# Moving the samples' state updates of a retention layer out of the head loop and beside the output products

## The chip, the cores and the metric
The kernel is one launch on one core of a Trainium2 chip. The metric is the device time in microseconds (us) of that launch, as the median of several runs. TensorE multiplies matrices, VectorE and ScalarE work element by element, GpSimd (POOL) and SyncE (SP) mostly issue transfers here.

## The reference
A two-layer decoder step for a prompt group (512 tokens) and a sample group (8 samples of 4 tokens, 32 columns), model width 2048, all in float32. Layer 0 has sliding-window attention and gated linear attention. Layer 1, with which this case deals, is multi-scale retention: 8 heads with key width 256 and value width 512. For each sample and head there is a state S of 256 x 512 (512 KB; 64 states, 33.6 MB), which comes in as `state_ret` and goes out updated:

```python
inner = jnp.exp((i + 1.0)[:, None] * log_gamma[None, :])[None, :, :, None]
o = jnp.einsum('bhqs,bshe->bqhe', a, v) + inner * jnp.einsum('bqhd,bhde->bqhe', q, s)
k_dec = k * jnp.exp((c - 1.0 - i)[:, None] * log_gamma[None, :])[None, :, :, None]
s_new = jnp.exp(c * log_gamma)[None, :, None, None] * s + jnp.einsum('bshd,bshe->bhde', k_dec, v)
```

The old state is needed twice: for the outputs o of the samples' queries, and for s_new, the decayed state plus the product of 4 decayed keys and 4 values. After the retention the heads are normed, gated and go through an output projection of 4096 x 2048, then a gated residual.

## The kernel before
Activations lie transposed, features on partitions, 544 columns (512 prompt, 32 sample), in two halves of 272. Projections multiply in three passes (high part by high part, high by low, low by high), so that a tile of 128 output features is 2 halves x 16 k-tiles x 3 = 96 matmuls. ScalarE makes the high part of a weight tile (`split_hi`), VectorE the low part (`split_lo`).

**The retention cores** (PE lines 2459 to 2627) run head by head. For each head h TensorE transposes values and keys (`values_transposed`, `keys_turned`), takes the scores (`head_scores`, L2509), the prompt's new state (`head_state`, L2522), the prompt outputs in four quarters (`head_output`, L2571), and the samples' outputs (`sample_outputs`, L2532 and L2536, with the 8 old states, in quarters of the array by columns). Between these stand the samples' state updates: `state_update(h, b)` (L2560), one pair of matmuls for each of the 8 samples. Its operands are stacks of 96 rows, made by ScalarE (`stacks`, L1245) and VectorE (`stacks_low`): values high, low, high and keys high, high, low of all 32 sample rows, masked for one sample by VectorE (`key_mask`, L1910). VectorE adds the product to the decayed state in place (`state_updated`, L1916). GpSimd then stores the state, waits until the store of the sample before has landed, and loads that buffer with the next head's state (L736 to L752). All 8 states of a head are in SBUF (`SB`, four in the upper half of the raw-weight buffer `W_raw`, four in `work`). SyncE's queue loads the heads' queries, keys, values and gates, and stores the gated outputs (`mixed_odd`).

**The output products** follow: `out_product(1)` and `out_product(2)` are the two halves of the 4096 rows, 16 tiles each; the sum goes through DRAM (`resid`) from the first to the second. Tiles 0 and 1 of the first are interleaved (`first_tiles`, L2595); from tile 2 on TensorE runs tile after tile (`product`, L2004). `product` takes a list `between` of four calls: at the middle and the end of the first half, and of the second half. In the second product it puts the transposing of the finished tile there. Per tile VectorE splits the next weights, evicts both halves with the gate and the residual (L1741, L1746), and raises `wy` when the tile is done. GpSimd waits for `wy`, then loads the residual of the tile after the next (L675) and stores the tile (L681 in the first product). SyncE loads weight tile n as soon as tile n - 2 has been split (L390, 1 MB), and after tile 7 of the first product the other half of the mixed rows (L550, 4.4 MB). Each engine's instructions run in the order written; each queue too.

Of the kernel before, what the change touches and what calls it, by code (L numbers as in the profile page):

```python
# [7 lines left out]
ALU = mybir.AluOpType  # L8
# [72 lines left out]
def shape_constants():  # L81
# [43 lines left out]
    c["ret"] = ret  # L125
    c["sel"] = (i[:, None] % 32 == np.arange(32)[None, :]).astype(np.float32)
# [3 lines left out]
def build(nc, I, O, C):  # L130
    ctx = ExitStack()
    with ctx:
# [61 lines left out]
        proj_d = dram("projected_odd", (HC, 12, 128, T))  # L194
        rel_d = dram("rel_rows", (HA, 384))
# [58 lines left out]
        ost = u(2760, 2, 5, 128)  # L254
# [22 lines left out]
        def w_raw(i, kh):  # L277
# [17 lines left out]
        KS = U[0:3 * NS, 2780:3036]  # L295
        r1 = u(3036, T)
        smp1 = u(4160, NS)
# [3 lines left out]
        VS, KM = STK[0:3 * NS, 0:512], STK[0:3 * NS, 512:768]  # L301
# [13 lines left out]
                 "p_raw0 p_raw1 p_hi p_lo p_free p_sum p_r p_c11 p_ev "  # L315
# [69 lines left out]
        def _(sp):  # L385
# [99 lines left out]

            def mixed_in(q):
# [13 lines left out]
            for h in range(HC):  # L500
# [4 lines left out]
                if n < HC:  # L505
# [7 lines left out]
                    if h == 0:  # L513
                        for j in range(3):
                            sp.wait_ge(p_st[j], B_st[j] + 16 * (NP // 3))
                        sp.wait_ge(s["p_rot"], B["p_rot"] + 2 * HC)
                    else:
                        sp.wait_ge(s["c_upv"], B["c_upv"] + 16 * h)
                    table_in(n)
                else:  # L520
# [3 lines left out]
                    mixed_in(0)  # L524
                state_out(h, 0)
# [19 lines left out]
            out_product(N_WA, woo[:, 0:KT, :], 1, 4)  # L545
            sp.wait_ge(s["nl"], 4 * KT)
            for j in range(2):
                sp.wait_ge(c_m[j], 32 * (HC // 2))
            for q in range(4):
                sp.dma_start(R3[:, 4 * q:4 * q + 4], mix_d[KT + 4 * q:KT + 4 * q + 4].rearrange("k p t -> p k t")).then_inc(raw[q], 16)  # L550
            out_product(N_WA, woo[:, 0:KT, :], 4)
            out_product(N_WB, woo[:, KT:2 * KT, :])
# [3 lines left out]
        def _(pool):  # L556
# [115 lines left out]
            def out_product(w, src, dst):  # L672
# [17 lines left out]
                if w == 1:  # L690
# [14 lines left out]
                with pool.Fori(0, KT // 2 - 1) as m:  # L705
                    steps(m)
                for j in range(2):
                    store(KT // 2 - 1, j)

# [34 lines left out]
            for h in range(HC):  # L744
                for b in range(NB):
                    pool.wait_ge(s["c_upv"], B["c_upv"] + 16 * h + 2 * b + 2)
                    pool.dma_start(O[9][0][b, h].rearrange("(k p) e -> p k e", p=128), SB[b]).then_inc(sst[b], 16)
                    if h < HC - 1 and b >= 1:
                        pool.wait_ge(sst[b - 1], 16 * h + 16)
                        load_state(h + 1, b - 1)  # L750
                if h < HC - 1:
                    pool.wait_ge(sst[NB - 1], 16 * h + 16)  # L752
                    load_state(h + 1, NB - 1)
# [20 lines left out]
        def _(act):  # L774
# [339 lines left out]
            def out_product(w, base):  # L1114
# [6 lines left out]

                def tiles(m, first=False, last=False):
                    for j in range(2):
# [4 lines left out]
                        if w == 2 and not (first and j == 0):  # L1128
                            rows_out(m * 2 + (j - 1), 1 - j)
                        if w == 0:  # L1130
# [5 lines left out]
                with act.Fori(1, KT // 2 - 1) as m:  # L1136
                    tiles(m)
# [107 lines left out]
            def stacks(h):  # L1245
                act.wait_ge(s["c_up"], B["c_up"] + 16 * h)
                act.wait_ge(s["c_cta"], B["c_cta"] + 3 * h + 3)
                act.wait_ge(s["c_kta"], B["c_kta"] + 5 * h + 5)
                for g in (0, 2):
                    A(VS[NS * g:NS * g + NS], CTs[0:NS], ACT.Copy).then_inc(s["c_vs"], 1)  # L1250
                for g in (0, 1):
                    A(KS[NS * g:NS * g + NS], KTKs[0:NS], ACT.Copy).then_inc(s["c_vs"], 1)
                A(KM[0:NS], KTKs[0:NS], ACT.Copy).then_inc(s["c_vs"], 1)
# [25 lines left out]
            def sample_rows(h):  # L1279
                act.wait_ge(s["c_so"], B["c_so"] + h + 1)  # L1280
# [8 lines left out]
            def squares(h):  # L1289
                act.wait_ge(s["c_coe"], B["c_coe"] + h + 1)  # L1290
                act.wait_ge(s["c_oe"], B["c_oe"] + 4 * h + 4)
                if h == HC - 1:
                    for b in range(3):
                        act.wait_ge(sst[b], 16 * HC)
# [6 lines left out]
            for h in range(HC):  # L1301
                final = h == HC - 1
                stacks(h)
# [16 lines left out]
                if not final:  # L1320
                    values_out(h + 1)
# [17 lines left out]
        def _(dve):  # L1339
# [377 lines left out]
            def out_product(w, base, l):  # L1717

                if w == 2:
                    for j in range(2):  # L1720
                        dve.wait_ge(yst_s[j], 256)
                def tiles(m, first=False, last=False):
                    for j in range(2):
# [11 lines left out]
                        link(V.tensor_copy(eps[:, 6:7], gp))  # L1735
                        if w == 1:
# [4 lines left out]
                        STT(y[:, 0:HALF], acc[:, 0, 0:HALF], eps[:, 6:7], resb[:, j, 0:HALF], ALU.mult, ALU.add).then_inc(s["ev"], 1)  # L1741
                        if w == 1 and last and j == 1:
# [17 lines left out]
                with dve.Fori(1, KT // 2 - 1) as m:  # L1760
                    link.loop(m - 1, 4)
                    tiles(m)
                    link.end(KT // 2 - 2)
# [139 lines left out]
            def stacks_low(h):  # L1903
                dve.wait_ge(s["c_vs"], B["c_vs"] + 5 * h + 5)
                dve.wait_ge(s["c_km"], B["c_km"] + 8 * h)
                link(TT(VS[NS:2 * NS], CTs[0:NS], VS[0:NS].bitcast(F32), ALU.subtract))
# [758 lines left out]
```

## Time and profile before
| | |
|---|---|
| median of 3 runs | 2823.62 us (2823.11 to 2835.96) |
| the profiled execution | 2828.82 us, its span 2827.2 us |
| TensorE busy | 2701.7 us (96%), weight loads beside it 2492.8 us |
| VectorE / ScalarE busy | 1560.1 us (55%) / 1036.5 us (37%) |
| mean granted TensorE clock | 0.981 of full speed |
| DMA | 496.34 MB, 176 GB/s over the span |

The span is from the first to the last instruction of one execution; the profiled execution's own time is taken beside it. Busy times are shares of the span, over stages with different limits.

### The profile page before, as it was taken

The page shows a single profiled execution, that of the slowest core. Times are in us where ns is not written, and L with a number is a line of the kernel's source. Part 1 is how long each engine was busy: PE and PEld are TensorE (multiplying, and loading weights), DVE is VectorE, ACT ScalarE, POOL GpSimd, SP SyncE. Part 2 cuts the span into 40 slices and gives each one's busy share as a digit, 9 for nine tenths or more (in the row PEclk, how much of TensorE's full clock was granted, in tenths as well). Part 3 has the DMA queues.
Part 4 walks back from the last instruction along what each step waited for, and adds up shares of the span by engine and source line. Part 5 has one row for each costly group of instructions (what it writes and reads, how often), then busy time and mean ns, then how long its engine had stood idle before and what let it go on. Part 6 is the DMA issues. An engine that isn't in the chain of part 4 may idle for free.

```text
span 2827.2 us, 50658 instructions
## 1 busy us (share of the span) xinstructions
PE 2701.7 (96%) x21190; PEld 2492.8 (88%) x21190; DVE 1560.1 (55%) x2213; ACT 1036.5 (37%) x1450; POOL 236.9 (8%) x365
## 2 busy tenths in 40 slices
PE   4799999999999998999999999999999999899998
PEld 3589998898899998999999999999985555899998
DVE  3345453233235337868777777868766667533331
ACT  3255554323323226433433434333334445212121
POOL 1020000000000000000000000000013232100111
PEclk8899999999999999999999999999999999999999
DMA  9984434666673442443443443443469999664442
GB/s 321 337 249 127 134 107 137 194 211 198 192 221 114 134 134 72 129 144 114 125 141 114 135 130 115 129 135 114 129 206 346 377 352 357 205 195 128 137 121 64
DMA packets 550782, 496.34 MB, mean 176 GB/s; under 512 B 13151, under 2 KB 492917, under 8 KB 550016
## 3 DMA queue, kind: packets, MB, share of 16 engines
q1 hardware_dynamic: 510368, 351.48, 42.1%
q0 software_dynamic: 40064, 141.73, 14.1%
q8 instruction: 168, 2.75, 0.4%
q14 instruction: 38, 0.31, 0.0%
q10 hardware_dynamic: 144, 0.07, 0.0%
HBM read 397.10 MB, written 99.25 MB: 176 GB/s over the span
## 4 chain that ended last, share of the span: by engine, by line
PE 86%; DMA 6%; DVE 5%; issue 2%; ACT 1%; POOL 0%; SPq 0%; ACTq 0%; DVEq 0%; POOLq 0%
PE PJ L2004 36%; PE PJ L2455 24%; PE AD L2455 10%; DMA W_raw<-in_ada_w_even 3%; PE AD L2023 2%; PE X L2522 2%; PE X L1986 1%; PE X L2536 1%; PE PJ L2369 1%; DVE W_raw L1916 1%; PE X L2509 1%; PE X L2023 1%; DMA out<-W_raw 1%; DMA W_raw<-in_w_in_even 1%; DVE work L1916 1%
## 5 line engine op out<-in xcount | busy, mean ns | idle before, releaser
L2004 PE MATMUL PJ<-act_hi,W_hi 128*128 128x272 f32 x2720 | 796.3, 293 | 0.5 <-DVE work L1741 0.4
L2004 PE MATMUL PJ<-act_hi,W_lo 128*128 128x272 f32 x2720 | 784.5, 288 | 0.0
L2004 PE MATMUL PJ<-act_lo,W_hi 128*128 128x272 f32 x2720 | 784.1, 288 | 0.0
L2004 PEld LDWEIGHTS PJ<-act_hi,W_hi 128*128 128x128 f32 x2720 | 513.3, 189 | 21.2 <-issue 19.3
L2004 PEld LDWEIGHTS PJ<-act_lo,W_hi 128*128 128x128 f32 x2720 | 513.4, 189 | 0.4
L2004 PEld LDWEIGHTS PJ<-act_hi,W_lo 128*128 128x128 f32 x2720 | 512.2, 188 | 0.0
L1348 DVE TENSOR_TENSOR W_lo<-W_raw,W_hi 128x2048 fp32r<-128x2048 f32 x89 | 203.9, 2291 | 239.0 <-ACT W_hi L790 238.2
L2455 PE MATMUL PJ<-act_hi,W_lo 128*128 128x272 f32 x1104 | 319.5, 289 | 0.0
L2455 PE MATMUL PJ<-act_hi,W_hi 128*128 128x272 f32 x1104 | 317.6, 288 | 0.4 <-DVE W_lo L1804 0.4
L2455 PE MATMUL PJ<-act_lo,W_hi 128*128 128x272 f32 x1104 | 317.9, 288 | 0.0
L1189 ACT ACTIVATE W_hi<-W_raw 128x1024 fp32r<-128x1024 f32 x184 | 190.3, 1058 | 326.1 <-PE AD L2455 223.0
L790 ACT ACTIVATE W_hi<-W_raw 128x2048 fp32r<-128x2048 f32 x89 | 169.9, 1910 | 286.1 <-PE PJ L2004 239.0
L1804 DVE TENSOR_TENSOR W_lo<-W_raw,W_hi 128x1024 fp32r<-128x1024 f32 x184 | 220.5, 1219 | 16.9 <-ACT W_hi L1189 16.9
L2455 PE MATMUL PJ<-mixed_act_hi,W_lo 128*128 128x272 f32 x736 | 213.6, 290 | 0.0
L2455 PE MATMUL PJ<-mixed_act_hi,W_hi 128*128 128x272 f32 x736 | 212.3, 288 | 0.0
L2455 PE MATMUL PJ<-mixed_act_lo,W_hi 128*128 128x272 f32 x736 | 211.0, 287 | 0.0
L2455 PEld LDWEIGHTS PJ<-act_hi,W_hi 128*128 128x128 f32 x1104 | 207.8, 188 | 0.6 <-DVE W_lo L1804 0.6
L2455 PEld LDWEIGHTS PJ<-act_lo,W_hi 128*128 128x128 f32 x1104 | 207.8, 188 | 0.0
L2455 PEld LDWEIGHTS PJ<-act_hi,W_lo 128*128 128x128 f32 x1104 | 207.6, 188 | 0.0
L1189 ACT ACTIVATE W_hi<-act_odd 128x1024 fp32r<-128x1024 f32 x138 | 145.3, 1053 | 165.0 <-DVE act_odd L1792 165.0
L1804 DVE TENSOR_TENSOR W_lo<-act_odd,W_hi 128x1024 fp32r<-128x1024 f32 x138 | 167.9, 1217 | 0.0
L2455 PEld LDWEIGHTS PJ<-mixed_act_lo,W_hi 128*128 128x128 f32 x736 | 138.8, 189 | 0.0
(494 smaller groups left out, 4688.7 us busy)
## 6 DMA issues: line engine op xcount, KB each, us to landing
W_raw<-in_w_in_odd SPq DMA_DIRECT2D x96, 1024.0 KB, 6.1
W_raw<-in_ada_w_even SPq DMA_DIRECT2D x24, 2048.0 KB, 9.9
W_raw<-in_ada_w_odd SPq DMA_DIRECT2D x24, 2048.0 KB, 8.4
W_raw<-in_w_in_even SPq DMA_DIRECT2D x40, 1024.0 KB, 11.2
W_raw<-in_w_out_odd SPq DMA_DIRECT2D x32, 1024.0 KB, 6.3
projected_odd<-act_odd POOLq DMA_DIRECT2D x48, 544.0 KB, 4.2
W_raw<-in_w_out_even SPq DMA_DIRECT2D x16, 1024.0 KB, 6.2
W_raw<-in_state_ret POOLq DMA_DIRECT2D x32, 512.0 KB, 7.6
```

The source lines that it names most:

```text
L790: A(WH[:, par], first_raw if isinstance(n, int) and n < 2 else slot[par], ACT.Copy).then_inc(s["hi"], 1)
L1189: A(w_hi(pos), w_src[pos], ACT.Copy).then_inc(s["p_hi"], 1)
L1348: TT(WL[:, par], raw_w, WH[:, par].bitcast(F32), ALU.subtract).then_inc(s["lo"], 1)
L1804: TT(w_lo(pos), w_src[pos], w_hi(pos).bitcast(F32), ALU.subtract).then_inc(s["p_lo"], 1)
L1916: STT(SB[b][:, kk], SB[b][:, kk], RTt[h % 2][:, T + NS + NB + 4:T + NS + NB + 5], bank, ALU.mult, ALU.add).then_inc(s["c_upv"], 1)
L1986: return nc.tensor.transpose(out, in_, ident[0:rows, 0:rows])
L2004: last = mm(PJ[:, c, 0:HALF], w[:, par, k], x[:, k, c * HALF:(c + 1) * HALF], start=(k == 0 and a == 0), stop=(k == KT - 1 and a == 2))
L2023: last = mm(bank[g:g + 32, 0:256], cs[:, 9 * k:9 * k + 32], w[:, k], start=(k < 4), stop=(k >= KT - 4), tile_position=(0, g))
L2369: last = mm(PJ[:, c, 0:HALF], w[:, par, k], x[:, k, c * HALF:(c + 1) * HALF], start=(k == 0 and a == 0), stop=(k == KT - 1 and a == 2))
L2455: last = mm(unit_bank[pos][:, 0:HALF], w[:, k], x[:, k], start=(pos in (0, 1, 4) and k == 0 and a == 0), stop=(k == 7 and a == 2), skip_gr ...
L2509: last = mm(out, q[:, 2 + kk, 128 * t:128 * t + 128], q[:, kk, 128 * t:SEQ], start=(kk == 0), stop=(kk == 1))
L2522: last = mm(X[:, kk, :], KTK[:, t, 128 * kk:128 * kk + 128], CT[:, t], start=(t == 0), stop=(t == 3))
```

## The change
`state_update`, `stacks`, `stacks_low`, `key_mask` and `state_updated` leave the cores. There each head only splits its 32 sample rows of values and keys (32 x 768) into a high part (`rows_hi`, ScalarE) and a low part (`rows_lo`, VectorE), and SyncE stores them to DRAM in three stacked versions (`rows_out`, five transfers). GpSimd loads the next head's states as soon as the head's sample outputs have read them; the cores store no state.

In the output products 16 steps x follow, each for four states (head x // 2, samples 0 to 3 or 4 to 7); steps 0 to 13 run in tiles 2 to 15 of the first product, steps 14 and 15 in tiles 2 to 5 of the second, half a step to a tile. For each step SyncE loads the 12 rows of each of four samples to partitions 0, 32, 64 and 96 (`step_rows`), ScalarE rounds them (`step_rows_rounded`), GpSimd loads the four states a second time (`step_states`), TensorE makes four products of 12 rows into four PSUM banks for each half of the key width (`updates`, through `between`), VectorE adds them to the decayed states (`updated`), and GpSimd stores them (`states_beside`). The loops over tiles are written out in these two products. Constants of the decay come from a new table `g4`. The final head's squares no longer wait for state stores.

```diff
+        def step_at(x):
+            return x + 2 if x < 14 else 18 + 2 * (x - 14)
...
+            def rows_out(h):
+                sp.wait_ge(s["c_km"], B["c_km"] + 2 * h + 2)
+                sp.dma_start(kv_d[h, 0], KVh.bitcast(F32)).then_inc(s["kv_out"], 16)
...
+            def step_rows(x):
+                sp.wait_ge(s["kv_out"], 80 * HC)
+                sp.wait_ge(s["c_km"], B["c_km"] + 2 * HC + 1)
+                sp.wait_ge(s["c_vs"], B["c_vs"] + 2 * HC + x)
+                for g in range(4):
+                    b = 4 * (x % 2) + g
+                    sp.dma_start(KVf[32 * g:32 * g + 12, :], kv_d[x // 2, :, 4 * b:4 * b + 4, :]).then_inc(s["sk_ld"], 16)
...
+                load(N_WA + n, (N_WA + n) % 2, w)
+                if 3 <= n < 18:
+                    step_rows(n - 3)
...
-                    pool.wait_ge(s["c_upv"], B["c_upv"] + 16 * (HC - 1))
...
+                if w == 1:
+                    pool.wait_ge(s["c_ms"], B["c_ms"] + HC)
+                    step_states(0)
+                    pool.wait_ge(s["c_so"], B["c_so"] + 2 * HC)
+                    step_states(1)
 
                 def steps(m):
                     for j in range(2):
                         wait_for(s["wy"], m * 2 + (16 * w + j + 1))
                         load(m + 1, j)
                         store(m, j)
+                        if w > 0:
+                            states_beside(16 * w + m * 2 + j - 16)
...
+            def step_states(x):
+                h, b0 = x // 2, 4 * (x % 2)
+                for b in range(b0, b0 + 4):
+                    if h > 0:
+                        pool.wait_ge(sst[b], 16 * h)
+                    pool.dma_start(SB[b], I["state_ret"][0][b, h].rearrange("(k p) e -> p k e", p=128)).then_inc(sld[b], 16)
+
+            def states_beside(n):
+                for x in range(16):
+                    if n == step_at(x) + (1 if x < 14 else 2):
+                        h, b0 = x // 2, 4 * (x % 2)
+                        pool.wait_ge(s["c_upv"], B["c_upv"] + 8 * x + 8)
+                        for b in range(b0, b0 + 4):
+                            pool.dma_start(O[9][0][b, h].rearrange("(k p) e -> p k e", p=128), SB[b]).then_inc(sst[b], 16)
+                        if x + 2 < 16:
+                            step_states(x + 2)
...
-            for h in range(HC):
+            for h in range(HC - 1):
                 for b in range(NB):
-                    pool.wait_ge(s["c_upv"], B["c_upv"] + 16 * h + 2 * b + 2)
-                    pool.dma_start(O[9][0][b, h].rearrange("(k p) e -> p k e", p=128), SB[b]).then_inc(sst[b], 16)
-                    if h < HC - 1 and b >= 1:
-                        pool.wait_ge(sst[b - 1], 16 * h + 16)
-                        load_state(h + 1, b - 1)
...
+                    if b % 4 == 0:
+                        pool.wait_ge(s["c_so"], B["c_so"] + 2 * h + b // 4 + 1)
+                    load_state(h + 1, b)
...
+                def step_rows_rounded(n):
+                    for x in range(16):
+                        if n == step_at(x) - 1:
+                            act.wait_ge(s["sk_ld"], 64 * (x + 1))
+                            act.wait_ge(s["c_up"], B["c_up"] + 8 * x)
...
+                            A(STK[:, :], KVf, ACT.Copy).then_inc(s["c_vs"], 1)
...
+                def updated(n, half):
+                    for x in range(16):
+                        if n in ((step_at(x),) if x < 14 else (step_at(x), step_at(x) + 1)):
+                            kk = half if x < 14 else n - step_at(x)
+                            for g in range(4) if x < 14 else (2 * half, 2 * half + 1):
+                                b = 4 * (x % 2) + g
+                                dve.wait_ge(s["c_up"], B["c_up"] + 8 * x + 4 * kk + g + 1)
+                                bank = X[:, g, :] if x < 14 else (X[:, 4, :], AD[:, :])[g % 2]
+                                STT(SB[b][:, kk], SB[b][:, kk], g4[:, x // 2:x // 2 + 1], bank,
+                                    ALU.mult, ALU.add).then_inc(s["c_upv"], 1)
...
+                        if w > 0:
+                            updated(n - N_WA, 0)
...
                         STT(y[:, 0:HALF], acc[:, 0, 0:HALF], eps[:, 6:7], resb[:, j, 0:HALF], ALU.mult, ALU.add).then_inc(s["ev"], 1)
+                        if w > 0:
+                            updated(n - N_WA, 1)
...
+                def updates(n, half):
+                    for x in range(16):
+                        if n in ((step_at(x),) if x < 14 else (step_at(x), step_at(x) + 1)):
+                            kk = half if x < 14 else n - step_at(x)
+                            pe.wait_ge(s["c_vs"], B["c_vs"] + 2 * HC + x + 1)
+                            for g in range(4) if x < 14 else (2 * half, 2 * half + 1):
+                                pe.wait_ge(sld[4 * (x % 2) + g], B_sld[4 * (x % 2) + g] + 16 * (HC + x // 2 + 1))
...
+                                r = slice(32 * g, 32 * g + 12)
+                                mm(bank, STK[r, 512 + 128 * kk:640 + 128 * kk], STK[r, 0:512], start=True, stop=True)\
+                                    .then_inc(s["c_up"], 1)
+
                 def beside(r, j):
-                    return [lambda: transposed(r, j)] + [lambda: None] * 3 if w == 2 else ()
+                    n = r + 1 + KT * (w - 1)
...
+                    if w == 1:
+                        return [lambda: updates(n, 0), lambda: None, lambda: updates(n, 1), lambda: None]
...
-                state_update(h, 0)
                 for e in range(3):
                     head_output(h, e)
-                    state_update(h, e + 1)
```

## Rows read from the trace of the kernel before

**Rows 1.** Stretches: length, busy us (count) of each engine, TensorE's clock, DMA share, GB/s.
```profile
2112.00:2418.00 306.00, 286.20 (x1319) 167.53 (x1317) 209.05 (x398) 140.01 (x219) 89.25 (x123) 0.98 0.97 352
2441.00:2610.00 169.00, 169.00 (x1350) 168.94 (x1348) 56.89 (x92) 32.19 (x24) 14.62 (x27) 1.00 0.56 165
...
2615.00:2700.00 85.00, 84.59 (x678) 84.33 (x677) 27.12 (x43) 16.64 (x20) 11.73 (x20) 1.00 0.48 133
```

**Rows 2.** Chain of waits, retention cores to output product: start, duration, what.
```profile
2115.30 1.01 PE X L2532 x2
...
2379.98 1.01 PE X L2532 x2
...
2418.94 0.27 DVE work L1916
...
2426.98 8.64 PE PJ L2595 x48
...
2441.67 168.50 PE PJ L2004 x1344
```

**Rows 3.** Timeline of TensorE, one head: start, duration, line, tiles, shape, count.
```profile
2187.49 1.01 PE L2532 MATMUL X<-act_hi_plain,W_lo_plain 32*32 32x512 f32 x2 [2.13 <-issue]
2188.43 1.92 PE L2536 MATMUL X<-W_raw,act_hi_plain 128*32 128x512 f32 x16
...
2194.34 1.04 PE L2560 MATMUL PJ<-row_stacks 96*128 96x512 f32 x2
2195.22 2.32 PE L2571 MATMUL X<-W_lo_plain,act_hi_plain 128*128 128x512 f32 x8
...
2213.56 0.73 PE L2560 MATMUL PJ<-row_stacks 96*128 96x512 f32 x2 [0.73 <-DVE row_stacks L1910]
2214.13 0.38 PE L1986 MATMUL X<-ident,act_lo_plain 128*32 128x128 f32 x2
...
2223.37 1.01 PE L2532 MATMUL X<-act_hi_plain,W_lo_plain 32*32 32x512 f32 x2 [0.20 <-issue]
```

**Rows 4.** Timeline of VectorE and SyncE's queue in the first output product.
```profile
2467.75 2.29 DVE L1348 TENSOR_TENSOR W_lo<-W_raw,W_hi 128x2048 fp32r<-128x2048 f32 x1 [0.92 <-ACT W_hi L790]
...
2458.18 12.43 SPq L390 DMA_DIRECT2D W_raw<-in_w_out_odd  x2
```

**Rows 5.** Timeline of GpSimd in the first output product, issues of transfers.
```profile
2467.59 0.54 POOL L675 DMA_DIRECT2D work<-resid  x1 [10.73 <-DVE work L1750]
2468.32 0.55 POOL L681 DMA_DIRECT2D resid<-work  x1 [0.19 <-issue]
```

**Rows 6.** Timeline of GpSimd in the retention cores, one issue of a store.
```profile
2197.38 0.73 POOL L747 DMA_DIRECT2D out<-W_raw  x1
```

**Rows 7.** View of line 747, the 64 stores of states.
```profile
DMA to landing us min/median/max: 3.2/7.0/11.3
```

**Rows 8.** View of line 737, 60 loads of states.
```profile
DMA to landing us min/median/max: 4.2/6.6/10.2
```

**Rows 9.** Transfers issued from 2418 to 2421: count, KB, median us to landing.
```profile
out<-work POOLq DMA_DIRECT2D x1, 512.0 KB, 3.3
```

**Rows 10.** View of line 734, four loads of states back to back.
```profile
L734 POOL DMA_DIRECT2D W_raw<-in_state_ret x4: 722/724/729, 2094.1 to 2096.3; - x4
...
DMA to landing us min/median/max: 7.1/9.8/12.0
```

**Rows 11.** Timeline of TensorE after the stop ahead of the output products.
```profile
2427.37 0.43 PE L2595 MATMUL PJ<-act_lo,W_hi 128*128 128x272 f32 x1
2427.60 0.43 PE L2595 MATMUL PJ<-act_hi,W_lo 128*128 128x272 f32 x1
...
2432.31 0.29 PE L2595 MATMUL PJ<-act_hi,W_lo 128*128 128x272 f32 x1
2432.43 0.29 PE L2595 MATMUL PJ<-act_hi,W_hi 128*128 128x272 f32 x1
```

**Rows 12.** Timeline of VectorE in a head, two state halves added.
```profile
2198.22 1.40 DVE L1916 SCALAR_TENSOR_TENSOR W_raw<-W_raw,work,PJ 128x512 f32<-128x512 f32 x2
```

More of the change, by code:

```diff
@@ L125, in shape_constants @@
     c["ret"] = ret
+    c["g4"] = np.tile(np.exp(NQ * np.log1p(-2.0 ** (-5.0 - np.arange(HC)))), (128, 1)).astype(np.float32)
     c["sel"] = (i[:, None] % 32 == np.arange(32)[None, :]).astype(np.float32)
@@ L703, in steps @@
                         store(m, j)
-                with pool.Fori(0, KT // 2 - 1) as m:
-                    steps(m)
+                        if w > 0:
+                            states_beside(16 * w + m * 2 + j - 16)
+                if w == 0:
+                    with pool.Fori(0, KT // 2 - 1) as m:
+                        steps(m)
+                else:
+                    for m in range(KT // 2 - 1):
+                        steps(m)
                 for j in range(2):
                     store(KT // 2 - 1, j)
+                    if w > 0:
+                        states_beside(16 * w + KT - 2 + j - 16)
+            def step_states(x):
[13 more added lines that the diff above has]
+                            step_states(x + 2)
             out_product(0, res_d[0], res_d[1])
@@ L1135, in out_product @@
                 tiles(0, first=True)
-                with act.Fori(1, KT // 2 - 1) as m:
-                    tiles(m)
+                if w == 0:
+                    with act.Fori(1, KT // 2 - 1) as m:
+                        tiles(m)
+                else:
+                    for m in range(1, KT // 2 - 1):
+                        tiles(m)
                 tiles(KT // 2 - 1, last=(w != 1))
@@ L1759, in out_product @@
                 tiles(0, first=True)
[L1760 to L1763, printed above, removed]
+                if w == 0:
+                    with dve.Fori(1, KT // 2 - 1) as m:
+                        link.loop(m - 1, 4)
+                        tiles(m)
+                        link.end(KT // 2 - 2)
+                else:
+                    for m in range(1, KT // 2 - 1):
+                        tiles(m)
                 tiles(KT // 2 - 1, last=True)
@@ L1958, in _ @@
                     head_sums(h)
+                    for k in range(4, 8):
+                        mixed_lo(1, k)
                 else:
                     values_copied(h + 1)
-                state_updated(h, 5)
-                key_mask(h, 6)
-                if final:
-                    for k in range(4, 8):
-                        mixed_lo(1, k)
-                state_updated(h, 6)
-                key_mask(h, 7)
-            state_updated(HC - 1, 7)
             for e in range(4):
@@ L2549, in head_norm @@
                     mm(X[:, 4, 0:HALF], ones[:, :], SQ[h][:, 0, HALF:T], start=True, stop=True).then_inc(s["c_ms"], 1)
-            def state_update(h, b):
-                pe.wait_ge(s["c_km"], B["c_km"] + 8 * h + b + 1)
-                for kk in range(2):
-                    if h == 0 and b == 0:
-                        if kk == 0:
-                            pe.wait_ge(s["p_c11"], NP - 2)
-                    else:
-                        pe.wait_ge(s["c_upv"], B["c_upv"] + 16 * h + 2 * b - 1 + kk)
-                    bank = X[:, 2 + kk, :] if h == HC - 1 and b >= 4 else PJ[:, kk, :]
-                    mm(bank, KM[:, 128 * kk:128 * kk + 128], VS, start=True, stop=True).then_inc(s["c_up"], 1)
             def head_output(h, e):
```

119 lines of the change are left out of this document (57 added, 62 removed).

## The prediction, written before the changed kernel was timed

> **What bounds the kernel now.** I read the table of stretches first, to see which engine fills each stage [rows 1]. The retention cores (306 us) are a stage in which TensorE is busy for 286.2 us, but the 16 DMA engines stand at a share of 0.97, at 352 GB/s: both are nearly full. In the output products (169 us for the first, then the second) TensorE is busy without a gap and the DMA engines are at about half: a tile there takes 168.50 / 14 = 12.04 us (1344 matmuls, 96 to a tile) [rows 2], and its 133 GB/s at a share of 0.48 make 0.48 x 12.04 = 5.8 us of all DMA engines per tile [rows 1].
>
> Then the chain of waits, for the length of a head [rows 2]. The first matmul of the samples' outputs (line 2532) begins at 2115.30 in head 0 and at 2379.98 in head 7: 264.68 us over 7 heads, 37.8 us each. From there to the steady product at 2441.67 it is 61.7 us; in it lies a stop of 8.0 us (2418.94 to 2426.98), in which VectorE adds the last state and gates the last head.
>
> Then TensorE's timeline of one head that hardly waits, 2187.49 to 2223.37, 35.9 us [rows 3]. A pair of state updates holds TensorE from 2194.34 to 2195.22, 0.88 us; another waits 0.73 us for VectorE's key mask and takes 0.57 us to 2214.13. The head has eight pairs, the other six at 0.54 to 0.67 us: 5.65 us in all.
>
> Last, the sub-steps of a tile in the output product and the landing times of the state transfers [rows 4 to 10], because the change hangs on them.
>
> **The change part by part.**
>
> *Retention cores: removed.* Without its eight pairs a head is 35.9 - 5.65 = 30.2 us of TensorE. VectorE loses 16 state additions and 8 masks per head and has nothing late left; GpSimd no longer stores 4.2 MB per head before it can load the next 4.2 MB, so the reads for head h+1 start right after head h's sample outputs, a head ahead of their use. What is late next is TensorE itself: a head still moves about 9.8 MB (states 4.2, queries to gates 3.3, mixed rows 1.1, the rest 1.2), 27 us at 352 / 0.97 = 363 GB/s, just under 30.2. The five small stores of sample rows per head stand on SyncE's queue between loads with a head of slack; I cost them at nothing, up to 3 us a head if that slack is gone. I take 30.5 us a head: 7 x 7.3 = 51 us gained. At the end, four pairs and two of the three state additions ahead of the gates go; the last gates still come some 5 us after TensorE runs out. I take 10 of the 61.7 us. Gain 61 us; bounds 35 (heads held at 34 us by transfers, final part 8) and 65.
>
> *Output products: the added matmuls.* 32 groups of four, each of 12 rows by 128 columns with 512 moving. Not in the trace as such. From above: four one after another at a pair's rate (0.57 / 2) 1.1 us. From below: the samples' outputs, in quarters of the array too, do 16 in 1.9 us [rows 3], 0.12 us each, so 0.5 us for four; nothing less shows. I take 0.4 to 0.5, near the lower end because these too are quarters. VectorE's 0.7 us per state half [rows 12], eight per tile, 5.6 us, fits beside its other work of a tile, the 2.29 us split [rows 4] and four shorter steps, in 12.04 us.
>
> *Output products: the states' transfers.* This decides. Step x (four states, 2.1 MB) runs in tile x + 2 for x up to 13. Two sets of buffers alternate. GpSimd stores step x's states after tile x + 3 is finished (it waits for that tile's `wy`), waits for each store to land, and only then loads step x + 2 into the same buffers. But step x + 2 runs in tile x + 4, the very next one, and its first half is issued a quarter into it. So from tile 4 to tile 15 (x = 2 to 13, twelve tiles) TensorE's in-order queue stands at a wait on `sld`, three quarters of a tile's products behind it, and behind these VectorE's eviction, its `wy`, and GpSimd's next store. It is a ring: nothing else runs ahead.
>
> The ring's length from E, the end of a tile: TensorE ends a tile at 2441.67 + 2 x 12.04 = 2465.7. GpSimd issues the residual load at 2467.59 and the store of y at 2468.32 [rows 4, 5], E + 1.9 and E + 2.6. The four stores follow at the 0.73 us that an issue takes [rows 6]: E + 3.3, 4.0, 4.8, 5.5. A state's store lands 7.0 us after its issue in the median, 3.2 to 11.3; a state's load 6.6 us, 4.2 to 10.2 [rows 7, 8]. The last state is there at E + 5.5 + 7.0 + 6.6 = E + 19.1. A bound from below: 5.5 + 3.2 + 4.2, E + 12.9. A lone store, with nothing else moving, took 3.3 us [rows 9]. From above: 5.5 + 11.3 + 10.2, E + 27.0. I take the median. These landings come from a stage whose queues are nearly full; here four go out at once and the tile's 1 MB of weights leaves SyncE in the same stretch (2458.18, 4.5 us into a tile [rows 4]). Four back-to-back loads before the first head landed after 7.1 to 12.0 us [rows 10]. By volume: 4.2 MB at 363 GB/s is 11.6 us of all DMA engines, with the tile's 5.8 us 17.4 us, which begin at about E + 2. That too gives E + 19.
>
> *By the Trainium skill*, "DMA: Bandwidth & Descriptors", section on the anatomy of one DMA on the gpsimd path: a fixed 2.0 us plus bytes over 436 GB/s, for 512 KB an estimated 3.2 us. The lone store agrees. Put in for both landings it would give E + 11.9 and a time near 2912 us. The same page's section "Issuing engines are not separate DMA queues" speaks the other way: all queues interleave on the same 16 engines, so a burst is as slow as its bytes; the burst of four loads agrees.
>
> TensorE reaches the wait at E + 12.04 / 4 = E + 3.0, so it stands 16.1 us. After a stop it also restarts at the lower clock: after the 8.0 us stop matmuls followed at 0.228 us (2427.37 to 2427.60), the 1.2 GHz level, until 2432.3, then at 0.126 us [rows 11]. That is 5.1 us for 22 matmuls in place of 2.8: 2.3 us. With 0.8 us for the groups (the last matmul of the first, the second whole), each of the twelve tiles grows by 16.1 + 2.3 + 0.8 = 19.2 us: 230 us.
>
> *The rest.* Tiles 2, 3 and 18 to 21 have their states in time (the loads start some 20 us or more ahead) and pay for groups alone: 4 us. After tile 15 GpSimd stands in the same store-and-load before it may issue the residual of tile 16; that issue comes at about E + 13, queues behind four states, and lands at about E + 18 to 20, where tile 16 ends at E + 12.9 and its eviction needs it: 8 us with the restart, bounds 0 and 12. The 4.4 MB of mixed rows for the second product, 12 us of all DMA engines, now fall into one or two of the stalled tiles: 6 us, bounds 0 and 12.
>
> **Sum**, made against the profiled execution, 2828.8 us (span 2827.2 and 1.6 around it): 2828.8 - 61 + 230 + 4 + 8 + 6 = 3016. That execution is 5.2 us over the median of the runs, 2823.6, so I forecast 3011 us as a median.
>
> **The rivals.**
> - *Short ring.* Transfers here land as lone ones do, since the cores' traffic is gone: E + 12.9, a stop of 9.9 us, 13.0 us per tile, 156 us. 2823.6 - 61 + 156 + 4 + 0 + 0 = 2923 us. For it: the stage's DMA share of 0.48. Against it: four at once and the weights beside them.
> - *Long ring.* Weights, mixed rows and states hold each other up as at worst in the cores: E + 27.0, 24.0 + 3.1 = 27.1 us per tile, 325 us. 2823.6 - 61 + 325 + 24 = 3112 us. For it: the burst that landed at 12.0. Against it: far less other traffic.
> - *No ring, the volume alone counts.* If loads do not have to wait for the tile before, because the two sets of buffers give a whole tile more than I read in the counts, then a tile of steps takes its 17.4 us of all DMA engines in place of 12.04: 14 x 5.4 = 75 us against the gain of 61, and with 4 us of groups 2842 us; if half of that hides in the tiles without steps, 2804 us: not slower. It decides if the states of the next step have landed by E + 3.0; against it stands the order of the waits, in which a load follows the end of the preceding tile by construction. The turning point inside my own sum: the added 19.2 us per tile would have to fall under (61 - 18) / 12 = 3.6 us, which even the fastest landings do not allow.
> - *The cores do not shorten.* They are held by transfers at 34 us a head: gain 35, with the ring of the forecast 3037 us.
>
> **How the numbers follow.** Forecast 0.55, short ring 0.2, long ring 0.1, cores not shortened 0.1, no ring 0.05. The range reaches from below the short ring to just under the long one, 2905 to 3100. A difference of 0.5% (14 us) is about what a measurement of this kernel tells from no change. No ring splits into 0.03 faster and 0.01 the same; its remainder and all other cases are slower, 0.96.
>
> **What would show it.** Right: twelve tiles of the first output product of some 31 us each, every one with one stop of TensorE of about 16 us at its first quarter, put down to a load of `in_state_ret`; stores then loads alternating on GpSimd, never both for two steps at once; a granted clock well under 1.00 in that stage; DMA engines not full there (about 6 MB in 31 us, 190 GB/s); heads of about 30.5 us with no line-2560 rows; a stop of some 8 us at tile 17. Wrong: tiles of the first output product near 12 or 17 us, heads still at 36 us or more, or a stop that a VectorE or ScalarE instruction ends.

## The result, and the profile after

The changed kernel takes 3064.24 us (median of 4 runs, 3063.55 to 3065.63); the kernel before, in its runs beside it, 2828.15 (2823.11 to 2835.96). The ratio is 1.083, 95% interval 1.080 to 1.086: slower by 8%. The forecast was 3011 with a range of 2905 to 3100.

Against the profiled span before (2827.2 us) the profiled span after, 3062.0 us, is 234.8 us longer. The same table of stretches, cut at the same stages as [rows 1] (length, busy us of the engines, TensorE's clock, DMA share, GB/s):

```profile
2112.00:2441.00 329.00, 304.12 (x1571) 193.42 (x1570) 148.42 (x272) 139.45 (x211) 61.48 (x88) 0.96 0.86 301
...
2420.00:2850.00 430.00, 228.31 (x1315) 197.69 (x1315) 125.32 (x185) 41.18 (x40) 89.33 (x130) 0.70 0.54 184
```

In the second line lies the cost: a stage of which TensorE works only about half (228 of 430 us), at a granted clock of 0.70, while the DMA engines are half empty too. Neither fills the stage; they take turns. The share of the DMA engines from 2390 to 2830 us, in tenths, in forty slices of 11 us:

```profile
DMA  8349329945904912931941950960860780690690
```

Nearly full and nearly empty slices alternate. In the round that begins with the stores of 2528.53 the share is full (1.03 in the view, 346 GB/s) from 2530.5 to 2544.5 and 0.00 from 2548.5 to 2558.5, where TensorE works without a gap. So inside the burst of transfers their bytes count, and the tile's products wait until the burst is over.

In the chain of waits, the retention cores and the last head:

```profile
2123.04 1.01 PE X L2623 x2
...
2334.73 0.97 PE X L2623 x2
...
2369.50 9.14 DMA mixed_odd<-act_lo_plain
...
2391.46 3.02 PE PJ L2072 x24
```

Line 2623 is the old line 2532. Seven heads take 2334.73 - 2123.04 = 211.69 us where [rows 2] has 264.68. And one round of the output product, from the end of one tile to the next, in the same view:

```profile
2454.36 2.16 POOL out L769 x3
...
2487.91 3.21 PE PJ L2072 x24
...
2493.80 2.17 POOL out L769 x3
2495.97 10.45 DMA out<-W_raw
...
2506.71 5.89 DMA W_raw<-in_state_ret
...
2512.64 0.79 PE X L2461
2513.43 8.55 PE PJ L2072 x48
2521.98 0.43 PE X L2461 x3
2522.41 3.21 PE PJ L2072 x24
...
2528.53 2.17 POOL out L769 x3
```

Line by line: stores of the four states (line 769), the last of them landing after 10.45 us, the load into the same buffer after another 5.89, the product that waited for it, three quarters of a tile, and the next stores. 2528.53 - 2493.80 = 34.7 us, and the chain has no other member. The round before, 2454.36 to 2493.80, took 39.4 us; the mixed rows of the second product load beside it. From the first such store (2420.72) to the twelfth (2801.12) eleven rounds take 380.4 us, 34.6 each; without that one, 34.1.

The waits of TensorE from 2380 us to the end, five of them (engine, tile and line, what was waited for: us, times, longest):

```profile
PE X L2461 <- issue: 165.8, 12, 16.8
...
PE X L2461 <- DMA work<-in_state_ret: 14.9, 17, 1.4
...
PE X L2461 <- DMA W_raw<-in_state_ret: 13.7, 16, 1.6
...
PE PJ L2437 <- DVE work L1833: 4.7, 1, 4.7
...
PE PJ L2072 <- DVE work L1825: 2.7, 1, 2.7
```

The first row is twelve long stops at the states' products, one per tile of the ring. For their first part, until the first load of a set is there, the view shows no releaser ("issue"); the other three loads are the short waits below it. The chain is what names the transfers. The last two rows belong to tiles 16 and 17.

### The profile page after: what moved, and what is told of

The parts are those of the page before. It is cut to its first block, busy times and chain, and to the rows that moved or that the text cites. A ratio compares the mean times of both kernels' runs of the same rounds, so it can differ in the third digit from the quotient of the medians.

```text
span 3062.0 us, 50290 instructions
## 1 busy us (share of the span) xinstructions
PE 2748.4 (90%) x21190; PEld 2517.9 (82%) x21190; DVE 1547.1 (51%) x2150; ACT 1035.6 (34%) x1442; POOL 283.7 (9%) x430
## 3 DMA queue, kind: packets, MB, share of 16 engines
q1 hardware_dynamic: 513248, 356.20, 39.4%
## 4 chain that ended last, share of the span: by engine, by line
PE 82%; DMA 11%; DVE 2%; issue 1%; POOL 1%; ACT 1%; ACTq 0%; SPq 0%; POOLq 0%; DVEq 0%
PE PJ L2072 33%; PE PJ L2546 22%; PE AD L2546 9%; DMA W_raw<-in_ada_w_even 3%; DMA out<-W_raw 2%; DMA out<-work 2%; PE AD L2091 2%; PE X L2054 2%; PE X L2650 2%; PE X L2613 2%; DMA work<-in_state_ret 1%; DMA W_raw<-in_state_ret 1%; PE X L2627 1%; POOL out L769 1%; PE X L2600 1%
## 5 line engine op out<-in xcount | busy, mean ns | idle before, releaser
L2072 PE MATMUL PJ<-act_hi,W_hi 128*128 128x272 f32 x2720 | 812.4, 299 | 2.8 <-DVE work L1825 2.7
L2072 PE MATMUL PJ<-act_hi,W_lo 128*128 128x272 f32 x2720 | 795.8, 293 | 0.0
L2072 PE MATMUL PJ<-act_lo,W_hi 128*128 128x272 f32 x2720 | 795.4, 292 | 0.0
L2072 PEld LDWEIGHTS PJ<-act_hi,W_hi 128*128 128x128 f32 x2720 | 525.3, 193 | 34.9 <-issue 33.1
L2072 PEld LDWEIGHTS PJ<-act_lo,W_hi 128*128 128x128 f32 x2720 | 525.7, 193 | 0.4
L2072 PEld LDWEIGHTS PJ<-act_hi,W_lo 128*128 128x128 f32 x2720 | 523.8, 193 | 0.0
L2546 PE MATMUL PJ<-act_hi,W_lo 128*128 128x272 f32 x1104 | 319.5, 289 | 0.0
L2546 PE MATMUL PJ<-act_lo,W_hi 128*128 128x272 f32 x1104 | 317.9, 288 | 0.0
L2546 PE MATMUL PJ<-act_hi,W_hi 128*128 128x272 f32 x1104 | 317.6, 288 | 0.4 <-DVE W_lo L1894 0.4
L2461 PE MATMUL X<-row_stacks 12*128 12x512 f32 x120 | 49.5, 609 | 197.0 <-issue 165.8
L2546 PEld LDWEIGHTS PJ<-act_hi,W_hi 128*128 128x128 f32 x1104 | 207.8, 188 | 0.6 <-DVE W_lo L1894 0.6
L2546 PEld LDWEIGHTS PJ<-act_lo,W_hi 128*128 128x128 f32 x1104 | 207.8, 188 | 0.0
L2546 PEld LDWEIGHTS PJ<-act_hi,W_lo 128*128 128x128 f32 x1104 | 207.6, 188 | 0.0
L2461 PEld LDWEIGHTS X<-row_stacks 12*128 12x128 f32 x120 | 18.1, 222 | 221.3 <-issue 169.6
```

Source lines behind the costliest of these rows:

```text
L2072: last = mm(PJ[:, c, 0:HALF], w[:, par, k], x[:, k, c * HALF:(c + 1) * HALF], start=(k == 0 and a == 0), stop=(k == KT - 1 and a == 2))
L2461: mm(bank, STK[r, 512 + 128 * kk:640 + 128 * kk], STK[r, 0:512], start=True, stop=True)\
L2546: last = mm(unit_bank[pos][:, 0:HALF], w[:, k], x[:, k], start=(pos in (0, 1, 4) and k == 0 and a == 0), stop=(k == 7 and a == 2), skip_gr ...
```

## The experiments

The theory after this result (*ring*): store, landing, load and landing of one step stand in series with the tile, and the landing of the stores is longer than forecast because the tile's weights move beside the burst. The rivals: *volume* (the transfers' bytes alone set the tile's length, wherever the loads stand) and *cores* (the retention cores or the opening lost what was forecast as gained).

**1. The cores alone.** All state updates beside the products are left out, with their loads and stores:

```
 def states_beside(n):
-    for x in range(16): ...
+    return
```

> The cores' part of the change alone: no step runs in the output products (the samples' new states are left out: no second load, no product, no addition, no store). If the cost lies in the steps, the heads stay at 30.4 us, every tile of the output products is back at 12.04 us, and the time is the kernel before minus the 53 us of the heads and some 10 us of the last head: about 2765 us. The last head's stop ahead of tile 0's last k-tiles (19.7 us in the changed kernel) should shrink to about 5 us if the 4 MB of state loads issued beside it made it long, and stay at 20 us if the order of the gates did. If the first 170 us of the changed kernel (7.8 us longer in its trace) are longer by the change, about 2773 us; if that was one execution's chance, 2765 us.

2772.42 us, ratio to before 0.978 (0.976 to 0.981). The gain of the cores is 2833.16 - 2772.42 = 60.7 us (in the traces, from head 0 to the end, 711.9 us become 647.2), and the cost of the steps 3064.24 - 2772.42 = 291.8. The *cores* rival falls. The last head keeps one stop, and the first product runs through its 14 tiles as in [rows 2]:

```profile
PE PJ L2631 <- DVE act_lo L1749: 4.3, 1, 4.3
```
```profile
2385.67 168.49 PE PJ L2043 x1344
```

**2. The store one tile earlier.** Each step's states are stored, and the step after next loaded, behind the tile that updates them. The next tile then has a whole tile's time, not a quarter, before it needs them.

```
-if n == step_at(x) + (1 if x < 14 else 2):
+if n == step_at(x) + (0 if x < 14 else 1):
```

> The stores of a step are issued at the end of the step's own tile, one tile earlier than in the changed kernel; nothing else. If the ring (end of tile, store, load, first quarter of the very next tile) sets the time: the states then have a whole tile more, the ring of some 21.5 us spans one tile and a quarter, so a tile is about 19 us, 20 with the transfers of two steps now beside each other, in place of 34.3: about 2890 us. If the volume of the states sets it (landing times that stretch with the bytes in flight), tiles stay well above 25 us: 2980 us or more. If TensorE waits for something else (the rounded rows), no change: 3064 us.

2875.12 us, ratio 1.014 (1.011 to 1.017): 189 us of the 292 are gone with not a byte less moved. So these 189 us are the ring's, and *volume* alone falls. The stretch of the first product and TensorE's waits now read:

```profile
2420.00:2700.00 280.00, 233.70 (x1576) 214.77 (x1575) 135.59 (x210) 50.50 (x48) 95.38 (x139) 0.87 0.91 315
```
```profile
PE X L2461 <- DMA W_raw<-in_state_ret: 20.6, 14, 3.7
```

The DMA share has gone from 0.54 to 0.91, and a tile takes 18.7 us (GpSimd issues its residuals from 2408.99 to 2614.34 over eleven tiles). What is left is not volume alone: the ring still closes, now over two tiles. In the chain one set's stores are issued at 2526.58, and the next stores of the same set at 2564.09; between them:

```profile
2528.01 9.36 DMA out<-W_raw
...
2539.11 8.89 DMA W_raw<-in_state_ret
```

Both landings are long at that share, so ring and volume are not told apart here. New in the chain is a wait for small transfers: sample rows of 36 KB landing 11.72 us after their issue, on SyncE's queue, which also loads weights and mixed rows.

**3. The weights out of the way.** SyncE issues a tile's weights only when the states of the step that the ring waits for have landed.

```
+if 7 <= n < 19:
+    for b in range(4 * ((n - 5) % 2), 4 * ((n - 5) % 2) + 4):
+        sp.wait_ge(sld[b], B_sld[b] + 16 * (HC + (n - 5) // 2 + 1))
```

> The changed kernel, but SyncE issues each weight tile only after the four states of the running step have landed, so that the 1 MB of weights no longer moves beside the burst of stores and loads. If the weights made the stores' landing 10.2 us in place of the 7.0 us that I had taken, it falls to about 7 us, a tile from 34.3 to about 30 us: 3064 - 12 x 4 = 3015 us. If four stores at once are slow by their own bytes, the landing stays at 10 us and the time within 10 us of 3064.

3027.53 us, ratio 1.069 (1.067 to 1.071): 37 us less than the changed kernel. The transfers issued from 2390 to 2830 us (tile, queue, count, KB, median us to landing), first of the changed kernel, then of this one:

```profile
W_raw<-in_w_out_odd SPq DMA_DIRECT2D x14, 1024.0 KB, 14.6
out<-W_raw POOLq DMA_DIRECT2D x24, 512.0 KB, 7.9
...
out<-work POOLq DMA_DIRECT2D x24, 512.0 KB, 8.9
```
```profile
W_raw<-in_w_out_odd SPq DMA_DIRECT2D x16, 1024.0 KB, 6.3
out<-W_raw POOLq DMA_DIRECT2D x28, 512.0 KB, 5.4
...
out<-work POOLq DMA_DIRECT2D x28, 512.0 KB, 5.7
```

The weights and the stores had stretched each other; apart, the weights land in 0.43 and the stores in some two thirds of the time. The chain of this kernel shows what it does to a round:

```profile
2480.80 2.17 POOL out L772 x3
2482.97 7.11 DMA out<-W_raw
...
2511.13 2.17 POOL out L772 x3
```

The last store, which is the one that counts, lands after 7.11 us, in all rounds but the one beside the mixed rows after 6.3 to 7.1 (6.7 on average), where the changed kernel has 10.0 in the same rounds. A round is 2511.13 - 2480.80 = 30.3 us; over the stage, without the round beside the mixed rows, 30.5 (34.1 in the changed kernel; the forecast had 31.2). The store's landing is what the weights had lengthened, by some 3.2 of the 3.6 us. That fits the bytes in the burst: beside TensorE's products (2527.1 to 2533.1) the weights take 6.0 us at a share of 0.67, 4.0 us of all DMA engines. I had expected 3015 us. The trace is of the fastest of the four runs (3017.12, with the short opening described below), so its rounds can be compared with those of the changed kernel, but not its span.

**4. No stores in the ring.** Only the last two steps are stored; of the others the updated states are left out of the output, and their loads don't wait for a store.

```
 def step_states(x): ...
-    if h > 0: pool.wait_ge(sst[b], 16 * h)
...
-for b in range(b0, b0 + 4):
-    pool.dma_start(O[9][0][b, h]...
+if x >= 14:
+    for b in range(b0, b0 + 4): ...
```

> The changed kernel, but the states of steps 0 to 13 are not stored (those outputs are left out) and a load does not wait for a store: the ring is only the load. If stores and loads stand in series, the 10.2 us of a store's landing go, while the loads, now four at once, land after 8 to 10 us in place of 6.3: the last state is there at about E + 14, a tile is about 27 us, the time 3064 - 12 x 7.5 = 2975 us. If only the loads had counted, no change; if loads and stores ran beside each other and bytes set the time, half the bytes give about half the stop, 2950 us, with loads landing after 6 us.

2973.64 us, ratio 1.049 (1.047 to 1.051), 91 us less than the changed kernel. In the chain the rounds have lost the stores, and the loads, now four at once, have become slower:

```profile
2470.83 2.14 POOL W_raw L758 x3
2472.98 9.01 DMA W_raw<-in_state_ret
...
2497.63 2.15 POOL work L758 x3
```

26.8 us from issue to issue, 27.4 over the stage without the round beside the mixed rows. The last of the four loads lands after 8.5 to 10.1 us in most rounds, against 6.3 behind staggered stores. This fits store and load in series, as expected (2975 us): 10.0 us of landing are out, but only 6.7 a round are gained, because what follows becomes the burst. It does not exclude that the bytes of the burst give the gain: four stores less are some 5.8 us of all DMA engines at the prediction's 363 GB/s.

**5. The steps spread over both products.** If volume is what is left in experiment 2, fewer states per tile should remove it: nine steps in tiles 2 to 15 (with the early store), seven in the second product over two tiles each.

```
 def step_at(x):
-    return x + 2 if x < 14 else 18 + 2 * (x - 14)
+    return (2, 3, 5, 7, 8, 10, 12, 13, 15, 17, 19, 21, 23, 25, 27, 29)[x]
```

> The changed kernel with its 16 steps spread: nine in tiles 2, 3, 5, 7, 8, 10, 12, 13, 15 of the first product, seven of two tiles each in tiles 17 to 30, each step stored at the end of its own last tile. A set of buffers is then loaded two tiles and a quarter ahead of its use, 27 us, against a ring of some 21.5 us. If the ring alone makes the cost, no tile stops for states, and the time is that of the cores alone, 2772 us, and 14 us for the 32 groups of matmuls: about 2790 us. If the volume counts as well: 16 x 11.6 us for states, 28 x 5.8 us for the tiles and 12 us for the mixed rows are 360 us of all DMA engines in 28 tiles of 12.04 us, 337 us; some 20 us of stops are left, mostly in the first product: about 2810 us. If a step costs by itself, wherever it runs, no better than 2875 us.

2838.54 us, ratio 1.0019 (1.0008 to 1.0030): 37 us below experiment 2, but 28 above the 2810 that I had expected. No long stop is put down to a state any more. TensorE's longest wait from 2320 us on, and what the chain shows for it:

```profile
PE X L2460 <- ACT row_stacks L1188: 18.0, 1, 18.0
```
```profile
2422.53 10.34 SPq L582
...
2447.93 19.43 SPq L508
...
2469.53 5.71 DMA work<-sample_rows_odd
```

SPq rows are SyncE issuing. Line 582 loads the mixed rows (1.1 MB each), line 508 is a step's small sample rows: the issue of a 36 KB row takes 19.4 us where megabytes were issued before it on the same queue, and the products wait 18 us for rows, not for states.

**6. First loads later, and 7. last head first.** The last head's stop at the gates is twice 4 us where state loads are issued beside it. Number 6 holds those loads until the gates are written; number 7 besides takes the states in an order that begins with the head whose buffers still hold a set, so that fewer are loaded.

```
+pool.wait_ge(c_m[1], 32 * (HC // 2))     # 6, ahead of the first loads
-h, b0 = x // 2, 4 * (x % 2)
+h, b0 = (x // 2 + 7) % 8, 4 * (x % 2)    # 7; the second first load is dropped
```

> As e5_steps_spread, but the first eight state loads wait until the last head's gated rows have been stored. If the burst of 4 MB made the store of these rows land late (9.1 us in the changed kernel) and with it the stop of TensorE ahead of tile 0's last four k-tiles, the store lands after 4 to 5 us, the stop falls from 8.0 us in VectorE's two waits to about 4.3 us as in e1_cores_alone, and the time is 5 to 8 us below e5_steps_spread. If not, the same or a little more.

> As e6_spread_late_first_loads, but the steps begin with head 7, whose states of samples 4 to 7 still lie in SBUF at the end of the cores: one load of four states less (2.1 MB, 5.8 us of all DMA engines) and only one burst of four at the start. If volume still stops tiles, 3 to 6 us below e6; if no tile stops for volume, the same within 2 us.

2841.03 us, ratio 1.0025 (1.0014 to 1.0036), and 2838.45, ratio 1.0023 (1.0013 to 1.0033): neither gains on number 5. The stop at the gates does fall to one of 4.3 us, but the first sample rows then land 14.17 us (number 6) and 12.37 us (number 7) after their issue, and the long wait for the rows stays (17.6 and 17.7 us). Fewer state loads change nothing; the order in SyncE's queue is what the chain points to, and number 8 tries it.

**8. Short queues.** Number 7, with the small rows issued by ScalarE, the mixed rows one quarter at a time, behind the loads of weight tiles 6, 9, 11 and 14, and the residuals of tiles 16 and 17 ahead of the last states on GpSimd's queue.

```
-if n == 7: ... for q in range(4): sp.dma_start(R3[:, 4*q:...
+if n in (6, 9, 11, 14): q = (6, 9, 11, 14).index(n) ...
-sp.dma_start(KVf[32 * g:32 * g + 12, :], ...
+act.dma_start(KVf[32 * g:32 * g + 12, :], ...
```

> As e7_spread_last_head_first, with the three stops that its trace still shows taken at their places: the sample rows of a step are loaded from ScalarE's queue, so that they no longer stand behind weights and mixed rows on SyncE's; the 4.4 MB of mixed rows go out one quarter at a time beside tiles 3, 6, 8 and 11; GpSimd issues the residuals of tiles 16 and 17 ahead of the last states of the first product. If these waits are queueing and not volume, the 21.6 us of stops for rounded rows and some 12 us around tile 16 go, and with them the restarts: 2838 - 36 = about 2800 us, below the kernel before (2833 us in the same runs). If the DMA engines' volume stands behind them (a share of 0.87 in that stretch), the stops come back under another name, as waits for states or weights, and the time stays within 10 us of 2838.

2817.59 us (6 runs, 2811.22 to 2820.31) against 2834.44 before beside it: ratio 0.9946 (0.9931 to 0.9961). This one is faster than both kernels, than the one before by 0.5% only, with no overlap of the runs. Its trace is of its fastest run; from head 0 to the end it has 693.6 us where the kernel before has 711.9, so the gain is not the opening. TensorE's two largest waits from 2300 us on, the stretch of the first product, and two groups in the chain:

```profile
PE X L2465 <- DVE W_raw L1805: 5.5, 7, 2.4
PE PJ L2441 <- DVE work L1837: 4.7, 1, 4.7
```
```profile
2350.00:2580.00 230.00, 215.37 (x1609) 205.66 (x1608) 128.62 (x204) 55.15 (x55) 69.25 (x104) 0.96 0.90 305
```
```profile
2407.89 0.44 PE X L2465 x4
...
2492.07 27.85 DMA W_raw<-in_w_out_odd
...
2782.85 0.42 PE X L2465
```

The 18 us wait is gone. From the first matmuls of the output products, ahead of the last gates, to the end it takes 46 us more than experiment 1 (2809.7 - 2346.67 = 463.0 against 2771.0 - 2354.36 = 416.6). Of that 18 x 0.44 + 28 x 0.42 = 19.7 us are the groups: a step spread over two tiles runs as groups of two, which cost as much as groups of four. In the first product the DMA engines stand at 0.90 and weights land as late as 27.85 us after their issue: there the volume may bind at last, or again SyncE's queue, which carries the mixed rows too. How the other 27 us divide between that, the restarts and a late residual I did not separate; I had expected 2800.

## Why the prediction held, and where it was off

The mechanism is the one forecast, and the time lies 1.8% above it: against the sum for the profiled execution, 3016, it is 3063.6, 47.6 us more. By its own steps:

- **Retention cores, 7 heads: right.** -53.0 us against -51; 211.69 / 7 = 30.24 us a head where I took 30.5. Transfers did not hold them, and the small stores cost nothing.
- **The end of the cores: half.** From the last head's first product to the steady product 2391.46 - 2334.73 = 56.7 us, where [rows 2] has 61.7: -5.0 in place of -10. Two additions and four pairs went, but the gate's rows now go out beside eight state loads and land after 9.14 us (above); with no such loads (experiment 1) one stop of 4.3 us is left, and the same stretch takes 50.2 us.
- **Tiles 2 to 15: right in kind, 35 us too small.** From 2391.46 to TensorE's last matmul of tile 15 at 2832.3 they take 440.9 us in place of 168.5: +272 against 230 for the ring, 6 for the mixed rows and 2 for groups. Twelve tiles stop, each once, as forecast: 165.8 / 12 = 13.8 us until the first load of a set is there, then short waits between the set's products until the last. In the round above TensorE stands from E + 3.0 (as forecast, where E = 2491.1 is the end of the tile before) to the last product at 2512.64, 18.5 us where I took 16.1.
- **The failed size is the store's landing.** In the same round the last store is issued by 2495.97, E + 4.9 (5.5 forecast); it lands after 10.45 us, 10.0 on average without the round beside the mixed rows (7.0); the load lands after 5.89, 6.3 on average (6.6); the quarters that follow take 8.55 us for what is 48 x 0.126 = 6.05 at the higher clock, so the restart costs 2.5 (2.3). The round without mixed rows is 34.1 us where the terms had made 31.2: 12 x 2.9 = 35 us, about the stage's whole excess. Experiment 3 shows the cause: with the weights kept out of the burst the last store lands after some 6.7 us and the round has 30.5. I had named the weights as an argument for the long ring and still took the median landing, of single stores in the cores [rows 7]; but a ring waits for the last of four. The second working, by volume, had the bytes right: from 2527.2 to 2547.8 the DMA share is 0.85, 17.5 us of all engines where I took 17.4. But the burst takes 20.6 us for them, to E + 22.2 (E = 2525.6 in that round) and not E + 19.
- **Mixed rows: right.** The round beside them is 39.4 - 34.1 = 5.3 us longer (6 forecast).
- **Tile 16 and the end: 2 us too small, and in part by luck.** +12.6 against 10.4, 8 of it for the residual and the rest for the later groups. From the end of tile 15 to tile 17's first matmul at 2854.72 it is 22.4 us, 13.6 before (2610.17 to 2623.75): the 8 us came as 8.8, but not as I had argued. The residual of tile 16 is issued at 2847.87, behind the store-and-load, and stops TensorE at tile 17 for only 2.7 us. Another 4.7 us (0.8 before) it stands ahead of tile 16, for which I had no term: VectorE first does the last step's four additions (line 1801) and seven parts of the mixed rows (line 1770), and only then the eviction that TensorE waits for.

```profile
2829.18 2.71 DVE work L1801 x4
2831.89 4.45 DVE act_lo L1770 x7
...
2847.87 5.99 DMA work<-resid
...
2854.72 3.26 PE PJ L2072 x24
```

- **An opening that I had no step for.** Head 0 begins at 2123.04, not 2115.30 [rows 2]: +7.7 us. It lies in the first 170 us, mostly in waits for the first weights (41.9 us, 35.8 before), a stage that the change does not touch. Experiments 3, 4 and 8, which have the same opening code, begin head 0 at 2115.13, 2116.18 and 2116.11, the other five between 2120.59 and 2125.02 (experiment 1 at 2123.80, with the 2773 us expected for a long opening). So that code does not always open long, and runs of the kernel before alone spread from 2823.07 to 2839.08; but each kernel has one trace, so what decides the opening stays open.

The sum of the differences, 7.7 - 2.0 + 5.0 + 34.8 + 2.2, is 47.7.

The restart and the groups are read from TensorE's timeline behind one stop:

```profile
2513.98 0.43 PE L2072 MATMUL PJ<-act_hi,W_lo 128*128 128x272 f32 x1
2514.21 0.43 PE L2072 MATMUL PJ<-act_hi,W_hi 128*128 128x272 f32 x1
...
2518.94 0.29 PE L2072 MATMUL PJ<-act_lo,W_hi 128*128 128x272 f32 x1
2519.07 0.29 PE L2072 MATMUL PJ<-act_hi,W_lo 128*128 128x272 f32 x1
...
2521.91 0.50 PE L2461 MATMUL X<-row_stacks 12*128 12x512 f32 x4
```

Matmuls follow each other at 0.227 us until 2518.5, the 1.2 GHz level, then at 0.125. The group of four takes 0.43 us in the chain, the price taken; four at the rate of a pair in [rows 3] would be 1.14, 2.7 times as much. *The Trainium skill* ("TensorE: Matmul & The Clock Gate", part 3, on the measured speedup against the span model) gives 3.07 times for four products of 32 rows side by side in the rows of the array; the trace, with 12 rows each and a rate taken from products of 96 rows, agrees roughly.

Of the rivals, *short ring* and *long ring* are told apart by the round: 34.1 us, where they have 25.0 and 39.1. (The long ring's sum left out the 4 us of groups; it would be 3116.) *No ring* was decided by the order of the waits, as argued. Experiment 2 gives it the loads one tile earlier and takes 2875 us, not 2804 to 2842: 18.7 us a tile is above the 17.4 of the volume, since the ring still closes over two tiles. Without long stops for states, in experiment 5, it is 2838.54. *The Trainium skill* ("DMA: Bandwidth & Descriptors", the anatomy of one DMA on the gpsimd path) would give an estimated 3.2 us for each landing, as the lone store had [rows 9]; the burst's 10.0 and experiment 3's 6.7 do not agree with it. What its section "Issuing engines are not separate DMA queues" states, that transfers of all issuing engines interleave on the same 16 DMA engines, fits both: in the burst their share is 1.03, and without SyncE's weights there the stores land sooner.

## What to carry to other kernels

Where a buffer goes store, landing, load, landing and use, write out when the next use comes: if it is one stage away, the landings are in series with the stage, however empty the DMA engines look on average. Price such a ring by the last transfer of the burst with everything that is issued beside it, not by the median of single ones. Then open the ring before cutting bytes (189 us here), spread the volume, and look at which small transfer stands behind a large one on its queue.

## What the runs showed of the hardware

- A 1 MB weight load and a burst of four 512 KB stores slow each other: apart, the weights land after 6.3 us and the last store after 6.7, together after 14.6 and 10.0. The stage's DMA share of 0.54 hides that the engines are full in the burst (1.03 for 14 us) and then idle (0.00 for 10 us).
- A transfer of 36 KB is held at its issue where large ones stand before it on the same queue: 19.43 us for one issue (experiment 5), and then 5.71 to land. Moved to ScalarE's queue, with the mixed rows issued one by one, the wait is gone (experiment 8); the two parts were not tried apart.
- Four small products whose data are there take 0.43 us together, and a group of two 0.42 (experiment 8): two more in the group cost nothing.
- Of four 512 KB loads the last lands after 6.3 us where they are issued one by one behind their stores, and in most rounds after 8.5 to 10.1 where they are issued at once (experiment 4).
